# Paired S5 tiles, twelve more weight chunks in high and low parts, and a split first gather in a one-core decoder layer

### What is the reference?

```python
z = x @ w_in                 # 2048 -> u 1024, q 1024, f 1024, i 1024, g 1024, gate_a 2048, gate_b 2048
# branch A, S5: 64 groups, 64 complex states each (32 tiles of 128 states in the kernel)
x_t = a * x_(t-1) + B @ u_t ;  y = Re(C @ x) + D * u ;  y_a = gelu(y) * sigmoid(gelu(y) @ w_glu)
# branch B, HGRN2: 8 heads with a 128x128 state
S_t = diag(f_t) S_(t-1) + k_t v_t^T ;  y_b = rms_norm(S_t^T silu(q_t)) * silu(g_t)
merged = sigmoid(gate_a) * (y_a @ w_branch_a) + sigmoid(gate_b) * (y_b @ w_branch_b)
h = layer_norm(alpha * x + merged @ w_out)
# a mixture of experts: the best of 4 groups, then 2 of its 8 experts, for each token
moe = sum_e combine[:, e] * (silu(h @ w_g[e]) * (h @ w_u[e])) @ w_d[e]
out = layer_norm(alpha * h + moe + sigmoid(h @ w_ple_gate) * (p @ w_ple_proj))
```

### What was edited?

S5 tiles are handled in pairs on TensorE: the input matmuls of two tiles, which use different rows of the array, alternate, and so do the output matmuls, which use different columns; the tiles rotate over three PSUM banks. On VectorE a tile's first four multiplications become two of double length, and the copy of its last column goes to ScalarE. The tiles are placed 1.5 chunks apart from chunk 13 to 43, then 0.75 chunks apart to chunk 52, and the HGRN steps fill chunks 54 to 71. Chunks 32 to 43 are split. Two gates of HGRN that took a sigmoid on ScalarE and a product on VectorE are one Silu on ScalarE. The first gather of tokens uses the split form, as the later ones do, and the split of `h` into parts comes ahead of it on ScalarE and VectorE. The masks of HGRN are loaded later and by GpSimd's queue, into a place that S5 uses before. The core of the diff:

```diff
-FILLERS = (40, 12)
+FILLERS = (40, 20)
...
-FIRST_GATHER = {0: (0, 1, 2), 1: (3, 4), 2: (5, 6, 7), 3: ()}
+FIRST_GATHER = {0: (0, 1, 2, 3), 1: (4, 5), 2: (6, 7), 3: ()}
...
-SPLIT_IN = 8
+SPLIT_IN = 11
...
-    xst = at("xst", R_AR + 55296, [P, 2, 2, T])
+    xpair = [at("xpair0", R_AR + 55296, [P, 2, 2, T]), at("xpair1", masks_at, [P, 2, 2, T])]
...
         s5_at = {}
+
+        def s5_time(tau):
+
+            return 13 + 1.5 * tau if tau < 21 else 43.75 + 0.75 * (tau - 20)
+
         for tau in range(NST):
-            c = 13 + 2 * tau if tau < 10 else 32 + (tau - 10) * 4 // 5
-            s5_at.setdefault(c, []).append(tau)
-        S5_END = 32 + 21 * 4 // 5 + 1
+            s5_at.setdefault(int(s5_time(tau) + 1e-6), []).append(tau)
+        S5_END = int(s5_time(NST - 1)) + 1
+        fin_at = {}
+        for i in range(NST // 2):
+            fin_at.setdefault(min(int(s5_time(2 * i + 1) + 1.5), S5_END), []).append(i)
+        s5_pe = {}
+        for i in range(NST // 2):
+            events = [(s5_time(2 * i) - 0.5, "in", i)]
+            if i < NST // 2 - 1:
+                events.append((s5_time(2 * i + 2) + 0.25, "out", i))
+            for when, what, pair in events:
+                s5_pe.setdefault(int(4 * when + 1e-6), []).append((when, what, pair))
         hg_at = {}
         steps = [(at_, p) for p, at_ in enumerate([0, 1, 1.75, 2.5, 3.25, 4, 4.75, 5.25, 5.75, 6.25])]
         for hh in range(HG):
...
-                hg_at.setdefault(S5_END + 1 + int(at_ + 11 * hg), []).append((hg, p))
-                hg_quarter[hg, p] = int(4 * at_) % 4
+                when = S5_END + 1 + (at_ + 11 * hg) * (N_GLU - S5_END - 1) / 22
+                hg_at.setdefault(int(when), []).append((hg, p))
+                hg_quarter[hg, p] = int(4 * when) % 4
         misc = {}
...
-                    pe.wait_ge(bu_read, tau - 1)
+            def s5_in(i):
+
+                if i >= 1:
+                    pe.wait_ge(bu_read, 2 * i - 1)
                 for ri in range(2):
-                    last = mm(bank[4 + tau % 2][:, ri * T:(ri + 1) * T], BBT[rows, ri, k, :],
-                              U[rows, k, 0:T], True, True)
-                last.then_inc(bu_ready, 1)
+                    for tau in (2 * i, 2 * i + 1):
+                        k, j = divmod(tau, 4)
+                        rows = slice(32 * j, 32 * j + 32)
+                        last = mm(bank[4 + tau % 3][:, ri * T:(ri + 1) * T], BBT[rows, ri, k, :],
+                                  U[rows, k, 0:T], True, True)
+                        if ri == 1:
+                            last.then_inc(bu_ready, 1)
 
             ybank = {}
 
-            def s5_c(tau):
-                k, j = divmod(tau, 4)
-                if j == 0:
+            def s5_out(i):
+
+                k, pair = divmod(i, 2)
+                if pair == 0:
                     ybank[k] = side(("y", k))
-                y = ybank[k][32 * j:32 * j + 32, :]
-                pe.wait_ge(xt_ready, tau + 1)
+                pe.wait_ge(xt_ready, 2 * i + 2)
                 for ri in range(2):
-                    last = mm(y[:, 0:T], CT[:, ri, k, 32 * j:32 * j + 32], xst[:, tau % 2, ri, :],
-                              ri == 0, ri == 1)
-                last.then_inc(xt_used, 1)
+                    for j in (2 * pair, 2 * pair + 1):
+                        last = mm(ybank[k][32 * j:32 * j + 32, 0:T], CT[:, ri, k, 32 * j:32 * j + 32],
+                                  xpair[i % 2][:, j % 2, ri, :], ri == 0, ri == 1)
+                        if ri == 1:
+                            last.then_inc(xt_used, 1)
                 for ri in range(2):
-                    xv = xs[:, ri, :].rearrange("p (b t) -> p b t", b=NB)[:, :, tau]
-                    last = mm(y[:, T:NT], CT[:, ri, k, 32 * j:32 * j + 32], xv, ri == 0, ri == 1)
-                if j == 3:
+                    for j in (2 * pair, 2 * pair + 1):
+                        xv = xs[:, ri, :].rearrange("p (b t) -> p b t", b=NB)[:, :, 4 * k + j]
+                        last = mm(ybank[k][32 * j:32 * j + 32, T:NT], CT[:, ri, k, 32 * j:32 * j + 32], xv,
+                                  ri == 0, ri == 1)
+                if pair == 1:
                     last.then_inc(misc_ready, 1)
+
+            def s5_quarter(c, m):
+
+                for _, what, i in sorted(s5_pe.get(4 * c + m, [])):
+                    (s5_in if what == "in" else s5_out)(i)
 
             def hgrn(hg, p):
                 H0 = hg * HG
...
                 if c == 10:
+                    ring[:] = [7]
+                    for b in (4, 5, 6):
+                        pe.wait_ge(misc_read[b], uses[b])
+                if c == S5_END:
+                    s5_out(NST // 2 - 1)
+                    pe.wait_ge(bu_read, NST)
                     ring[:] = [6, 7]
-                    for b in (4, 5):
-                        pe.wait_ge(misc_read[b], uses[b])
-                for tau in s5_at.get(c, []):
-                    s5_b(tau)
-                    if tau >= 2:
-                        s5_c(tau - 2)
-                if c == S5_END:
-                    s5_c(NST - 2)
-                    s5_c(NST - 1)
                     pe.wait_ge(yt_ready, KW)
...
                     pe.wait_ge(lo_done, split_count(c) + 1)
-                    dense_chunk(c, c // 4, 4, c % 4, c % 4 == 3, XH, XL, None, c % RD, split_count(c) % RH)
+                    dense_chunk(c, c // 4, 4, c % 4, c % 4 == 3, XH, XL, None, c % RD, split_count(c) % RH,
+                                steps_of_quarter)
...
-                last.then_inc(misc_ready, 1)
-
-            def first_gather(u):
-
-                b = side(("ga", 0, 0, u))
-                if u == 0:
-                    pe.wait_ge(norm_act, 3)
-                    pe.wait_ge(zeroed, 3)
-                    pe.wait_ge(sel_ready, 1)
-                sel = [selm[:, 0, 0, :].bitcast(F32), selm[:, 0, 1, :].bitcast(F32), sels[0:NB, 0, :].bitcast(F32)]
-                for q in range(2):
-                    ks = slice((2 * u + q) * 128, (2 * u + q + 1) * 128)
-                    for tt, (t0, tn) in enumerate(TOK):
...
-                            first_gather(u)
+                            gather(0, 0, u)
...
-                    s_const, 16)
 
...
+            pool.wait_ge(xt_used, NST)
             pool.wait_ge(outT, 1)
+            pool.dma_start(masks[:, :, :], t["consts"][:, C_MASK:C_END].rearrange("p (h n) -> p h n", h=8)).then_inc(
+                s_mask, 16)
...
+                for i in fin_at.get(c, []):
+                    act.wait_ge(xt_ready, 2 * i + 2)
+                    nc.scalar.activation(fin[:, :, 2 * i:2 * i + 2],
+                                         xpair[i % 2][:, :, :, T - 1].rearrange("p t r -> p r t"),
+                                         ACT.Copy).then_inc(fin_read, 1)
...
-                        if z in (1, 4):
-
-                            n = (z == 4) * KW + j
-                            act.wait_ge(acc_read[(m + 2) % 4], blk + (m >= 2))
-                            nc.scalar.activation(sigtmp[:, n % 2, :], src, ACT.Sigmoid).then_inc(sig_ready, 1)
-                            continue
                         if z == 3 and m == 0:
                             act.wait_ge(blk_ready, 2)
                         if z == 5 and j == 0:
...
-                        nc.scalar.activation(dst, src, ACT.Copy if z in (0, 3) else ACT.Sigmoid).then_inc(
+                        func = {0: ACT.Copy, 1: ACT.Silu, 3: ACT.Copy, 4: ACT.Silu}
+                        nc.scalar.activation(dst, src, func[z] if z in func else ACT.Sigmoid).then_inc(
                             acc_read[m], 1)
...
-                    for tt, (t0, tn) in enumerate(TOK):
+                    for n, tt in enumerate(NORM_ORDER):
+                        tn = TOK[tt][1]
                         nc.scalar.activation(htok[0:tn, tt, :], htok[0:tn, tt, :], ACT.Identity,
                                              bias=nmr[0:tn, tt:tt + 1],
                                              scale=rstd[0:tn, tt:tt + 1]).then_inc(norm_act, 1)
-
+                        if n == 0:
+                            act.wait_ge(norm_act, 1)
+                            act.wait_ge(zeroed, 1)
+                            nc.scalar.activation(hS[0:NB], by_k(htok[0:NB, 2, :]), ACT.Copy).then_inc(h_high, 1)
+
+            for half in range(2):
+                ks = slice(8 * half, 8 * half + 8)
+                for tt in range(2):
+                    act.wait_ge(norm_act, 2 + tt)
+                    nc.scalar.activation(hH[:, tt, ks], by_k(htok[:, tt, :])[:, ks], ACT.Copy).then_inc(h_high, 1)
             act.wait_ge(gm_neg, 1)
             nc.scalar.activation(gex[:, :, :], gex[:, :, :], ACT.Exp).then_inc(r_exp, 1)
...
-                bu = bank[4 + tau % 2][:, :].rearrange("p (r h t) -> p r h t", r=2, h=2)
-                x = xst[:, tau % 2]
+                bu = bank[4 + tau % 3][:, :].rearrange("p (r t) -> p r t", r=4)
...
                 def tab(tb):
...
```

(124 more changed lines are left out.)

### Where does the old version spend its time?

How to read it: one execution, slowest core, us unless ns; L and a number is a source line. 1 busy time by engine, 2 the same in 40 slices (tenths; PEclk the granted TensorE clock), 3 DMA queues, 4 the chain that set the end, 5 groups by cost and what they waited for, 6 DMA issues and landing times.

```text
span 1491.0 us, 21399 instructions
## 1 busy us (share of the span) xinstructions
PE 1375.6 (92%) x8793; PEld 1048.8 (70%) x8793; DVE 773.6 (52%) x1512; ACT 345.7 (23%) x514; POOL 93.0 (6%) x98
## 2 busy tenths in 40 slices
PE   7988999999999999999999999898988899998772
PEld 6988998777778878879999985473734255665230
DVE  4788778888886457455575443503032222121238
ACT  3532332000020120144343343420112021121020
POOL 3830000000010010100100001000000000000000
PEclk9999999999999999999999999999999899999887
DMA  9534444323333453545654485999999999998982
GB/s 254 171 114 142 144 168 142 105 94 113 114 122 113 138 180 114 173 145 191 194 170 170 152 300 193 354 389 386 403 409 409 409 405 382 407 401 317 409 347 80
DMA packets 140536, 351.17 MB, mean 236 GB/s; under 512 B 20808, under 2 KB 21936, under 8 KB 140424
## 3 DMA queue, kind: packets, MB, share of 16 engines
q1 hardware_dynamic: 137312, 339.88, 62.1%
q0 software_dynamic: 3120, 9.84, 2.1%
HBM read 342.52 MB, written 7.18 MB: 235 GB/s over the span
## 4 chain that ended last, share of the span: by engine, by line
PE 78%; DMA 8%; DVE 7%; SPq 3%; issue 2%; ACT 1%; POOL 0%; DVEq 0%; ACTq 0%
PE bank L536 77%; DMA mslot<-in_w_exp_up 4%; DMA mslot<-in_w_exp_down 3%; DVE atok L2502 1%; SPq L1234 1%; DVE lo L1685 1%; DMA raw<-in_w_in 1%; DVE ynorm L2628 0%; DVE ynorm L2633 0%; DMA out<-Sf 0%; SPq L1156 0%; DVE stats L2583 0%; DVE ws L1860 0%; PE bank L946 0%; ACT hi L1387 0%
## 5 line engine op out<-in xcount | busy, mean ns | idle before, releaser
L536 PE MATMUL bank<-XT,raw 128*128 128x264 f32 x1280 | 298.7, 388 | 0.0
L536 PEld LDWEIGHTS bank<-XT,raw 128*128 128x128 f32 x1280 | 238.5, 190 | 41.5 <-issue 3.1
L1685 DVE TENSOR_TENSOR lo<-raw,hi 128x2048 fp32r<-128x2048 f32 x68 | 162.0, 2384 | 121.4 <-ACT hi L1387 121.2
L1387 ACT ACTIVATE hi<-raw 128x2048 fp32r<-128x2048 f32 x67 | 128.2, 1914 | 214.2 <-PE bank L536 214.0
L536 PE MATMUL bank<-mslot,Xg 128*32 128x512 f32 (+1 forms) x1024 | 143.6, 648 | 27.8 <-DMA mslot<-in_w_exp_up 27.8
L536 PE MATMUL bank<-XH,hi 128*128 128x264 f32 x512 | 149.6, 292 | 5.2 <-DVE Q L2119 3.7
L536 PE MATMUL bank<-XL,hi 128*128 128x264 f32 x512 | 147.6, 288 | 0.0
L536 PE MATMUL bank<-XH,lo 128*128 128x264 f32 x512 | 146.8, 287 | 0.0
L536 PE MATMUL bank<-HT,mslot 128*128 128x264 f32 x512 | 116.6, 387 | 0.0
L536 PEld LDWEIGHTS bank<-mslot,Xg 128*32 128x32 f32 (+1 forms) x1024 | 38.4, 121 | 109.5 <-issue 108.8
L536 PEld LDWEIGHTS bank<-HT,mslot 128*128 128x128 f32 x512 | 96.5, 190 | 18.0 <-issue 1.7
(11 more groups left out here) (426 smaller groups left out, 2201.2 us busy)
## 6 DMA issues: line engine op xcount, KB each, us to landing
raw<-in_w_in SPq DMA_DIRECT2D x72, 1024.0 KB, 4.9
mslot<-in_w_exp_gate SPq DMA_DIRECT2D x128, 512.0 KB, 10.4
mslot<-in_w_exp_up SPq DMA_DIRECT2D x128, 512.0 KB, 11.4
mslot<-in_w_exp_down SPq DMA_DIRECT2D x60, 1024.0 KB, 14.2
raw<-in_w_out SPq DMA_DIRECT2D x16, 1024.0 KB, 5.0
mslot<-in_w_ple_gate SPq DMA_DIRECT2D x16, 1024.0 KB, 13.4
raw<-in_w_branch_b SPq DMA_DIRECT2D x8, 1024.0 KB, 5.1
raw<-in_w_branch_a SPq DMA_DIRECT2D x8, 1024.0 KB, 5.1
```

Of the source, the lines that this page charges most:

```text
L536: return nc.tensor.matmul(out, w, x, start=start, stop=stop)
L1387: nc.scalar.activation(hi[:, s % RH, :], raw[:, n % RD, :], ACT.Copy).then_inc(hi_done, 1)
L1685: v.tensor_tensor(lo[:, n % RD, :], raw[:, n % RD, :], hi[:, s % RH, :].bitcast(F32), ALU.subtract).then_inc(lo_done, 1)
```

### How fast was the old version?

| | |
|---|---|
| time, median of 3 runs | 1497.56 us (1497.41 to 1498.57) |
| profiled execution | 1492.83 us, span 1491.0 us |
| PE busy | 1375.6 us, 92% of the span |
| DVE busy | 773.6 us, 52% |
| ACT busy | 345.7 us, 23% |
| HBM read | 342.52 MB |
| chain that ended last | PE 78%, DMA 8%, DVE 7% |

### What was expected?

The prediction took TensorE as the bound where the change acts, with VectorE taking over in chunks 13 to 43. Its terms, 37 - 5 + 2 = 34 us less, gave 1464 us, range 1444 to 1488.

### Did it help?

The edit saved 3.1% of the run time.

The changed kernel takes 1449.8 us, median of four runs (1448.27 to 1455.79); the kernel before took 1497.76 us in the same comparison (1497.41 to 1498.57). The ratio is 0.9686, with a 95% interval from 0.9658 to 0.9715: 48 us less. The profiled execution took 1448.27 us, its span is 1446.2 us, 44.8 us shorter than that of the kernel before (1491.0 us).

The account below looks back on a forecast made before the run.

Parts of the forecast that it names:

- Overlap on different rows: S5 input matmuls on TensorE: pairing should halve the 2.2 us of S5 matmuls a tile, though no row showed it for different rows.
- its way to a slower kernel, 1512 us: Rows do not overlap, a chunk with a tile takes 2.4 + 6.9 us plus waits, HGRN's steps stall TensorE; slower: 0.09.
- Chunks 13 to 43: 37 us: These 31 chunks fall from 251 to 214 us, with VectorE becoming the bound near 20.7 us for three chunks.
- Twelve more split chunks save 20 us: Splitting twelve more chunks, at 5.7 us each alone, saves 20 us of TensorE and costs VectorE 2.4 us each.
- HGRN's squeeze: Later chunks keep their sum of work; HGRN's steps, squeezed from 22 chunks into 18, give back some 5 us in waits.
- The first gather: Its 48 plain matmuls become 80 shorter passes, 12 us less; low parts go ahead, experts await weights: 2 us counted.
- VectorE's relief: VectorE's S5 tile falls from 6.9 to about 6.4 us by two longer multiplications and the copy that leaves.
- 32 us were forecast: Chunk 15 to 71: the 37 us gained in chunks 13 to 43, less 5 us of waits in later chunks.

### Why the time came out near the forecast, and which terms did not hold

**The main cause.** Two S5 tiles that use different rows (input matmuls) or different columns (output matmuls) of TensorE's array run at once when they are issued in turn, and TensorE bounded the chunks that have S5 tiles: before the change it was busy for all of the 235.2 us from the end of chunk 15 to that of chunk 43. Its record of an S5 input matmul fell from 282 to 142 ns, that of an output matmul from 263 to 132 ns. With the tiles at their old places and no more chunks split than before, the kernel took 1447.9 us, as fast as with the whole change (1449.8 us); with the two matmuls of each pair then moved a quarter of a chunk apart, so that they do not overlap, it took 1489.8 us, and the part from chunk 15 to 71 grew from 481.1 to 518.0 us, with TensorE's busy time from 477.2 to 514.8 us. So the pairs are worth 37 us there (42 us between the medians), all of what this part gains against the kernel before (33.8 us), and the split first gather is worth the other 9 us.

**Overlap on different rows.** The forecast halved the 2.2 us of S5 matmuls a tile and said that no row showed it for different rows; its way to a slower kernel, 1512 us, began there. Rows overlap as well as columns, each by a factor of two, so that branch had no ground. It was too dark besides: with all of the change but no overlap at all, neither on rows nor on columns, the kernel took 1477.7 us. The Trainium skill's page "TensorE: Matmul & The Clock Gate", Part 3, says that small matmuls at different tile positions run "concurrently in the same array", and gives 3.07 times for four tiles in rows. Here two tiles gave 282/142 = 2.0; no run here shows four in rows.

**Chunks 13 to 43: 37 us, right as a sum.** Forecast was that VectorE takes over as the bound, at 20.7 us for three chunks. Measured from chunk 15 to 31 are 112.9 us for 16 chunks, 21.2 us for three, as before (113.1 us), and chunks 32 to 43 went from 122.1 to 85.5 us, 21.4 us for three: 36.8 us less. That VectorE alone sets this pace is not shown: from chunk 15 to 31 TensorE is busy for 108.9 us and VectorE for 101.4 us. But TensorE now waits in these chunks for VectorE's low parts, which it did not before (changed kernel, 140 to 340 us: us in total, times, longest):

```profile
PE bank L553 <- DVE lo L1706: 6.0, 5, 1.5
```

**"Twelve more split chunks save 20 us": the term that did not hold.** As time it is worth nothing here, and as TensorE's work it was too large: with the twelve chunks put back to plain float32 TensorE was busy for 14.2 us more, not 20; where the rest went was not followed. With the pairs in place and the tiles where they were, TensorE already needs only 104.5 us for chunks 32 to 43 and 105.9 us for 16 to 31. To split the twelve chunks as well, the tiles must be spread over the chunks before them (112.9 us: 7 us lost, 3.2 us of it more work for TensorE and 3.8 us its waits) and go on into later chunks (282.1 against 270.7 us: 11 us lost); 19 us are gained in between (85.5 against 104.5 us). Without the new places, splitting them cost 27 us from chunk 15 to 71, and the kernel took 1478.3 us: in chunks 32 to 43 VectorE was busy for 123.8 of 128.6 us. With the new places but the chunks plain the kernel took 1466.5 us. New places and split chunks need each other, and together bring 0.6 us, which is within the noise. The forecast took the change's sum for the sum of its parts and never priced the pairs alone.

**HGRN's squeeze: 5 us forecast, 3.0 us measured** in the sum from chunk 44 on against the kernel before. The forecast was that the work there stays the same and the waits grow. So it came: TensorE is busy for 274.2 us before and 274.4 us after, and stands still for 4.9 and 7.7 us. (It counted six single tiles there before; there were seven.) Against the same pairs at the old places the stretch is 11.4 us longer: 7.4 us more busy time of TensorE, with four more tiles and a clock of 0.99 instead of 1.00, and 4.0 us more of standing still. What the squeezed HGRN steps alone cost was not tried.

**The first gather: 2 us forecast, 8.8 us measured.** The forecast weighed the shorter gather against the low parts that go ahead of it, and wrote that the experts wait for their weights. It did not follow that wait to its start: the weights wait for free slots, and slots come free when TensorE reaches them, behind the gather. The first refill of the slots moves by 1 us, but the third comes 13 us earlier, and the weights move at 382 instead of 313 GB/s for 40 us. With the gather put back to plain float32, and the split of `h` behind it, the kernel took 1459.9 us, and its refills stood within 0.2 us of those of the kernel before, counted from the last result of `w_in`. This term makes 5 to 7 of the 14 us by which the kernel is faster than the 1464 us forecast; 4 us more lie before chunk 15, which the forecast did not count, and 2 us in the part from chunk 15 to 71, where 32 us were forecast and 33.8 us measured. The rest is the difference between the medians (48 us apart) and the profiled executions (44.8 us).

**VectorE's relief.** A tile on VectorE became shorter as forecast, 6.7 to 6.4 us (two multiplications of 0.68 us for four of 0.42 us, one copy less), but alone it moved nothing: with the pairs apart, the old places and the plain chunks the last result of `w_in` came at 655.8 us, where it had come at 656.1 us.

**What stays open.** The late masks and the Silu for two gates were not tried alone, and neither were the pairs without VectorE's shorter tile and the third PSUM bank, which all kernels with pairs have. Before chunk 15 the kernels differ by up to 4 us (137.6 to 141.8 us), which runs of the same program also do by 3 us, so a small gain there can not be told from the times. The trace shows one place where the Silu acts: at the end of chunk 15 of the kernel before, TensorE waits for a gate's product on VectorE, which comes behind an S5 tile there (140 to 340 us, same columns).

```profile
PE bank L536 <- DVE Q L2119: 3.7, 1, 3.7
```

From 142 to 144 us the granted clock is then 0.50, which is why the first stretch of that kernel has a mean of 0.98. None of the seven kernels with the Silu has this wait.

### What carries over to other kernels?

Before a bound engine's work is spread over other engines, see whether its own instructions can overlap: here two narrow matmuls on different rows or columns, issued in turn, cost half as much each, and this needed no other placement. Price each part of a change alone as well as in the sum: here two parts were sized against each other, and together were worth nothing beyond the third. Where transfers bound a stage, look for what delays their first refills, since a pause there comes back at the end (here 6.6 us of transfers, and 7 to 9 us of time).

### What did the runs show of the hardware that was not expected?

With split chunks at the old places, TensorE waited 26 us in all for VectorE in chunks 32 to 43, and its clock fell too. Four stretches of 4 us of that kernel (same columns; the last but two is the PEclk):

```profile
286.00:290.00 4.00, 4.00 (x33) 3.48 (x32) 2.96 (x7) 2.19 (x2) 0.00 (x0) 1.00 0.48 133
290.00:294.00 4.00, 3.95 (x33) 3.74 (x31) 3.93 (x7) 0.00 (x0) 0.00 (x0) 1.00 0.33 129
294.00:298.00 4.00, 0.10 (x2) 0.13 (x4) 3.83 (x12) 2.12 (x2) 0.00 (x0) 0.82 0.73 228
298.00:302.00 4.00, 4.00 (x25) 3.12 (x25) 3.83 (x11) 0.00 (x0) 0.00 (x0) 0.50 0.09 34
```

TensorE runs at 2.4 GHz with 33 records in 4 us, stands still from 294 to 298 us, and in the next 4 us is busy all the time at 1.2 GHz with 25 records. Over the stretch from 243.5 to 372.1 us the clock's mean is 0.89 of full, where the pairs with plain chunks at the same places keep 1.00. So a wait of TensorE for another engine can cost more than its length. This kernel loses 24 us against those pairs in that stretch; how much of it is the clock's the runs do not separate, since VectorE is busy for 123.8 of the 128.6 us.
